# Turning raw rows and applying the first norm's factor behind the projections, in a decoder layer

## What was changed

The raw rows are turned, with `x` itself read at a stride of eight elements as the stationary operand, and the sums of squares run beside. The factor 1/rms comes later: ScalarE's roots stand behind the first block's splits; VectorE forms two diagonal matrices of the factors, and TensorE multiplies them by the unit matrix (two float32 products of 128 columns) behind the first block, which lays the factors along the free axis. Results of kind T are multiplied by that row on VectorE (all of them), results of kind V by a factor per partition on ScalarE (all of them), and the gates' tanh takes half the factor as its scale. The unit matrix is loaded first and without the constants next to it; the small loads are issued behind the third weight block instead of the second; the bias table's product moves from ahead of result 6 to ahead of result 10.

```diff
-            sp.dma_start(x[:, 0, :], a["x"][0, 0:P, :]).then_inc(s_x[0], 16)
-            sp.dma_start(cst[:, 0:C_GE], a["constants"][:, 0:C_GE]).then_inc(s["cst"], 16)
-            sp.dma_start(x[:, 1, :], a["x"][0, P:TOK, :]).then_inc(s_x[1], 16)
+            sp.dma_start(ident, a["constants"][:, C_ID:C_ID + P]).then_inc(s["cst"], 16)
+            for t in range(NT):
+                sp.dma_start(x[:, t, :], a["x"][0, t * P:(t + 1) * P, :]).then_inc(s_x[t], 16)
...
-                if u == 1:
+                if u == 2:
                     small_loads()
...
 # ScalarE
-            root(1, ss[:, 0:1], 1.0 / D, rs[:, 0:1], s["rms"])
...
-            high_part(act, 0, 0)
             for j in range(4):
                 act.wait_ge(s["tr1"], j + 1)
                 for k in (2 * j, 2 * j + 1):
                     last = nc.scalar.activation(hT_hi[:, k, :], bank[4 + j][:, (k % 2) * TOK:(k % 2 + 1) * TOK], ACT.Copy,
                                                 scale=gmix[:, k:k + 1])
                 last.then_inc(s["hTh"], 1)
-                if j < 3:
-                    high_part(act, 0, j + 1)
+                high_part(act, 0, j)
+            act.wait_ge(s["sums"], 1)
+            for t in range(NT):
+                nc.scalar.activation(rs[:, t:t + 1], ss[:, t:t + 1], ACT.Sqrt, bias=eps, scale=1.0 / D).then_inc(s["rms"], 1)
             for half in range(2):
                 high_part(act, 1, half)
+            act.wait_ge(s["norms"], 1)
...
-                    if i % 2 == 0:
+                    if kind == "V":
                         act.wait_ge(s["proj"], i + 1)
...
+                        nc.scalar.activation(vv[:, to[1], V_AT[to[0]]:V_AT[to[0]] + wide], bank[i % 8][:, 0:wide], ACT.Copy,
+                                             scale=rs[:, to[1]:to[1] + 1]).then_inc(s["projA"], 1)
...
-                                     scale=0.5).then_inc(s["tanh"], 1)
+                                     scale=rs_half[:, t:t + 1]).then_inc(s["tanh"], 1)
...
 # VectorE
+            for t in range(NT):
+                dve.wait_ge(s_x[t], 16)
+                last = nc.vector.tensor_tensor_reduce(out=merged[:, t, :], in0=x[:, t, :], in1=x[:, t, :], scale=1.0, scalar=0.0,
+                                                      op0=ALU.mult, op1=ALU.add, accum_out=ss[:, t:t + 1])
+            last.then_inc(s["sums"], 1)
...
+            dve.wait_ge(s["rms"], NT)
+            link(nc.vector.reciprocal(rs[:], rs[:]))
+            nc.vector.tensor_scalar(rs_half, rs[:], 0.5, None, ALU.mult)
+            for t in range(NT):
+                last = nc.vector.tensor_scalar(rs_cols(t), ident, 0.0, rs[:, t:t + 1], ALU.mult, ALU.add)
+            last.then_inc(s["norms"], 1)
             for half in range(2):
                 low_part(dve, nc.vector, 1, half)
+            dve.wait_ge(s["row_norms"], 1)
+            nc.vector.tensor_copy(rs_rows, bank[7][:, 0:TOK]).then_inc(s["row_norms"], 1)
...
-                    if i % 2:
+                    if kind == "T":
...
+                        nc.vector.scalar_tensor_tensor(out=dst, in0=src, scalar=scale, in1=norms,
+                                                       op0=ALU.mult, op1=ALU.mult).then_inc(s["projD"], 1)
-                if u == 0:
+                if u == 2:
                     bias_vectors()
...
 # TensorE
             for t in range(NT):
+                pe.wait_ge(s_x[t], 16)
                 for k in range(KD):
-                    if k % 4 == 0:
-                        pe.wait_ge(s["hk"], t * (1 + k // 4) + 1)
                     c = (k % 2) * TOK + t * P
-                    last = nc.tensor.transpose(bank[4 + k // 2][:, c:c + P], hk[:, t, k, :], ident)
+                    last = nc.tensor.transpose(bank[4 + k // 2][:, c:c + P],
+                                               x[:, t, :].rearrange("p (q k) -> p k q", k=KD)[:, k, :], ident)
...
+            pe.wait_ge(s["norms"], 1)
+            for t in range(NT):
+                last = mm(bank[7][:, t * P:(t + 1) * P], rs_cols(t), ident, start=True, stop=True)
+            last.then_inc(s["row_norms"], 1)
+
             for i in range(ends[0], len(blocks)):
-                if i == 6:
+                if i == 10:
                     pe.wait_ge(s["small"], 16 * 9)
+                    evacuated(pe, 7)
                     mm(bank[7][0:12, 0:MAP], relb[:], onehot[:], start=True, stop=True).then_inc(s["table"], 1)
```

More of the change, by code:

```diff
@@ L261, in hybrid_decoder_layer @@
         dram_vec = nc.dram_tensor("dram_vec", (12, MAP), F32, kind="Internal").ap()
+        rs_half = lam[:, 6:8]
+        rs_cols = lambda t: hk[:, 0, t, :]
+        rs_rows = merged[:, 1, 0:TOK]
         ident = cst[:, C_ID:C_ID + P]
@@ L287, in hybrid_decoder_layer @@
         names = """cst small wr late scratch biasT hk tr1 dvec lamx lame proj projA projD scores sread norm probs
-            maps logs ptps dd pt gate tanh pv oev bsq brms ob oTps oTs br mrg first_half bf x1 piece1 piece2 second_half row_sum queries_two squared
+            maps logs ptps dd pt gate tanh pv oev bsq brms ob oTps oTs br mrg first_half bf x1 piece1 piece2 second_half norms row_norms queries_two squared
             half0 half1 last_half scaled rs h2T parts1 remains parts2 parts3 squared2 total mTps mTh mTl hTh hTl high low wo h2ps lg_ps eg sums e2 asg
@@ L353, in hybrid_decoder_layer, with evacuated @@
         s_over_slot = sem("s_over_slot")
+        def evacuated(eng, i):
+            alike = [j for j, b in enumerate(blocks[:i + 1]) if b[2] == blocks[i][2]]
+            eng.wait_ge(s["projA"] if blocks[i][2] == "V" else s["projD"], len(alike))
         def arrived(eng, unit):
@@ L434, in small_loads @@
                 sp.dma_start(sinks[:], a["swa_sinks"][0].partition_broadcast(P)).then_inc(s["small"], 16)
-                sp.dma_start(cst[:, C_GE:], a["constants"][:, C_GE:]).then_inc(s["tri"], 16)
+                sp.dma_start(cst[:, C_SLOT:], a["constants"][:, C_SLOT:]).then_inc(s["tri"], 16)
             def released(u):
@@ L613, in link @@
                 act.wait_ge(s["chain_a"], chain[0])
-            def root(n, src, scale, dst, done):
-                act.wait_ge(s["sums"], n)
-                nc.scalar.activation(dst, src, ACT.Sqrt, bias=eps, scale=scale).then_inc(done, 1)
             act.wait_ge(s["warm"], 3)
             link(nc.scalar.activation(warm, warm, ACT.Sqrt))
-            root(1, ss[:, 0:1], 1.0 / D, rs[:, 0:1], s["rms"])
[L624 to L627, removed]
-            act.wait_ge(s["cst"], 32)
[L629 to L634, removed]
-            high_part(act, 0, 0)
+            act.wait_ge(s["cst"], 32)
             for j in range(4):
@@ L642, in _ @@
                 last.then_inc(s["hTh"], 1)
-                if j < 3:
-                    high_part(act, 0, j + 1)
+                high_part(act, 0, j)
+            act.wait_ge(s["sums"], 1)
+            for t in range(NT):
+                nc.scalar.activation(rs[:, t:t + 1], ss[:, t:t + 1], ACT.Sqrt, bias=eps, scale=1.0 / D).then_inc(s["rms"], 1)
             for half in range(2):
                 high_part(act, 1, half)
+            act.wait_ge(s["norms"], 1)
             for u in range(6):
                 for i in range(ends[u - 1] if u else 0, ends[u]):
-                    if i % 2 == 0:
+                    unit, col, kind, to, scale = blocks[i]
+                    if kind == "V":
                         act.wait_ge(s["proj"], i + 1)
-                        dst, src, scale = block_out(i)
-                        nc.scalar.activation(dst, src, ACT.Copy, scale=scale).then_inc(s["projA"], 1)
+                        wide = V_WIDE[to[0]]
+                        nc.scalar.activation(vv[:, to[1], V_AT[to[0]]:V_AT[to[0]] + wide], bank[i % 8][:, 0:wide], ACT.Copy,
+                                             scale=rs[:, to[1]:to[1] + 1]).then_inc(s["projA"], 1)
                 for half in range(2 if u < 5 else 0):
@@ L880, in link @@
                 dve.wait_ge(s["chain_d"], chain[0])
-            def normalise(t, ks, done):
-                nc.vector.tensor_scalar(hk[:, t, ks, :], x[:, t, :].rearrange("p (q k) -> p k q", k=KD)[:, ks, :],
-                                        rs[:, t:t + 1], None, ALU.mult).then_inc(done, 1)
             nc.vector.memset(ones_bf[:], 1.0).then_inc(s["bf"], 1)
@@ L915, in _ @@
                 last.then_inc(s["hTl"], 1)
+            dve.wait_ge(s["rms"], NT)
[4 more added lines that the diff above has]
+            last.then_inc(s["norms"], 1)
             for half in range(2):
                 low_part(dve, nc.vector, 1, half)
+            dve.wait_ge(s["row_norms"], 1)
+            nc.vector.tensor_copy(rs_rows, bank[7][:, 0:TOK]).then_inc(s["row_norms"], 1)
+            dve.wait_ge(s["row_norms"], 2)
             def bias_vectors():
@@ L937, in _ @@
             neg_lam = lam[:, 5:6]
[L939 to L944, removed]
             for u in range(6):
                 for i in range(ends[u - 1] if u else 0, ends[u]):
-                    if i % 2:
```

(28 more changed lines are left out.)

## The computation

```python
def rmsnorm(x, g):
    y = x32 * lax.rsqrt(jnp.mean(x32 * x32, axis=-1, keepdims=True) + NORM_EPS)
    return (y * g).astype(x.dtype)

h = rmsnorm(x, g_mix[l])
proj = h @ w_in[l]                  # (256, 1024) @ (1024, 2816): q, k, v of branches A, B, C, D
...
merged = sigmoid(h @ w_gate[l, 0]) * (branches[0] @ w_br[l, 0])
for i in range(1, N_BRANCH):
    merged = merged + sigmoid(h @ w_gate[l, i]) * (branches[i] @ w_br[l, i])
x = x + merged @ w_o[l]
x = x + hierarchical_moe(rmsnorm(x, g_ffn[l]), ...)
return rmsnorm(x, g_final)
```

## Where the time went without the edit

| what | before |
|---|---|
| median of 3 runs | 709.2 us (707.84 to 709.97) |
| profiled execution, its own time | 708.31 us |
| its span | 706.5 us |
| TensorE matmul busy | 681.2 us (96%) |
| VectorE busy | 246.4 us (35%) |
| ScalarE busy | 192.7 us (27%) |
| mean DMA rate | 345 GB/s of 243.57 MB |
| chain that ended last, by engine | PE 73%, DMA 17%, DVE 5%, ACT 2%, issue 2% |

### One profiled run, no edit

The page is one execution under the profiler, slowest core; times in us unless marked ns, Lnnn a source line. Parts: engine busy times, 40 slices in busy tenths (PEclk is TensorE's granted clock), DMA queues, the critical chain, the costliest instruction groups (busy, mean ns, idle before and its releaser), DMA issues.

```text
span 706.5 us, 9936 instructions
## 1 busy us (share of the span) xinstructions
PE 681.2 (96%) x4047; PEld 398.2 (56%) x4047; DVE 246.4 (35%) x528; ACT 192.7 (27%) x305; POOL 5.2 (1%) x9
## 2 busy tenths in 40 slices
PE   9999999999999999999999999999989898998995
PEld 6999887777777864344344344344344343453433
DVE  7563566667677772121121121121121010210212
ACT  6443565588565421110110010010010010100113
POOL 0000000000000000000000000000000000000000
PEclk9999999999999999999999999999999999999998
DMA  8897741383659959999999999999999999999994
GB/s 311 290 274 232 280 138 54 106 298 119 179 160 384 397 250 376 418 428 426 425 428 427 424 428 426 429 427 426 429 429 428 429 429 424 429 423 428 417 397 169
DMA packets 47053, 243.57 MB, mean 345 GB/s; under 512 B 10352, under 2 KB 13608, under 8 KB 33704
## 3 DMA queue, kind: packets, MB, share of 16 engines
q1 hardware_dynamic: 46568, 241.45, 85.7%
q0 software_dynamic: 448, 1.59, 0.7%
HBM read 241.96 MB, written 1.07 MB: 344 GB/s over the span
## 4 chain that ended last, share of the span: by engine, by line
PE 73%; DMA 17%; DVE 5%; ACT 2%; issue 2%; POOLq 0%; SPq 0%; DVEq 0%; ACTq 0%
PE bank L1759 25%; DMA unit<-in_w 17%; PE bank L1822 10%; PE bank L1434 7%; PE bank L1435 7%; PE bank L1436 7%; PE bank L1737 4%; PE bank L1836 2%; DVE low L340 2%; PE bank L1837 1%; PE bank L1416 1%; PE bank L1796 1%; PE bank L1769 1%; ACT prob L679 1%; PE bank L1661 1%
## 5 line engine op out<-in xcount | busy, mean ns | idle before, releaser
L1759 PE MATMUL bank<-unit,xT 128*64 128x512 f32 x1024 | 229.7, 601 | 11.4 <-DMA unit<-in_w 10.4
L1759 PEld LDWEIGHTS bank<-unit,xT 128*64 128x64 f32 x1024 | 75.8, 138 | 150.2 <-issue 144.5
L1822 PE MATMUL bank<-unit,hidT 128*64 128x512 f32 x480 | 106.3, 595 | 0.0
L1434 PE MATMUL bank<-high,hT_hi 128*128 128x512 f32 (+2 forms) x208 | 79.7, 383 | 1.6 <-DVE low L340 1.1
L1435 PE MATMUL bank<-low,hT_hi 128*128 128x512 f32 (+2 forms) x208 | 77.4, 372 | 0.0
L340 DVE TENSOR_TENSOR low<-unit,high 128x2048 fp32r<-128x2048 f32 (+1 forms) x34 | 70.7, 2098 | 10.3 <-ACT high L335 10.2
L1822 PEld LDWEIGHTS bank<-unit,hidT 128*64 128x64 f32 x480 | 33.1, 137 | 61.5 <-issue 60.0
L1436 PE MATMUL bank<-high,hT_lo 128*128 128x512 f32 (+2 forms) x176 | 65.1, 370 | 0.0
L335 ACT ACTIVATE high<-unit 128x2048 fp32r<-128x2048 f32 (+1 forms) x34 | 59.1, 1758 | 14.6 <-DMA unit<-in_w_in 12.0
L1311 DVE TENSOR_TENSOR y_lo<-bank,y_hi 128x512 fp32r<-128x512 f32 x30 | 20.8, 692 | 94.1 <-ACT y_hi L823 94.1
L1737 PEld LDWEIGHTS bank<-pick,hk 128*128 128x128 bf16 x768 | 44.4, 98 | 13.5 <-issue 12.2
(11 more groups left out here) (253 smaller groups left out, 681.4 us busy)
## 6 DMA issues: line engine op xcount, KB each, us to landing
unit<-in_w SPq DMA_DIRECT2D x80, 2048.0 KB, 30.4
unit<-in_w SPq DMA_DIRECT2D x24, 1024.0 KB, 10.9
unit<-in_w_gate SPq DMA_DIRECT2D x8, 2048.0 KB, 9.9
unit<-in_w SPq DMA_DIRECT2D x12, 512.0 KB, 15.8
unit<-in_w_in SPq DMA_DIRECT2D x2, 2048.0 KB, 18.0
unit<-in_w_o SPq DMA_DIRECT2D x2, 2048.0 KB, 10.6
unit<-in_w_in SPq DMA_DIRECT2D x6, 512.0 KB, 7.6
unit<-in_w_in SPq DMA_DIRECT2D x3, 1024.0 KB, 12.1
```

Of the source, the lines that this page charges most:

```text
L1434: mm(dst, a_hi, b_hi, start=first, stop=False)
L1759: last = mm(bank[4 + w][g * CAP:(g + 1) * CAP, :], xT[:, k, g * CAP:(g + 1) * CAP], rhs, start=(k == 0), stop=(k == KD - 1))
L1822: last = mm(bank[6 + n][g * CAP:(g + 1) * CAP, :], hidT[:, c, g * CAP:(g + 1) * CAP], rhs[:, c, n * BANK:(n + 1) * BANK], start=(c == 0), ...
```

## Forecast, written ahead of the run

TensorE was taken to bound the kernel where the change acts; 1.2 + 0.5 = 1.7 us on 709.2 gave 710.9 us, 8 in 10 between 709.2 and 713.2 (faster 0.10, same 0.52, slower 0.38).

## Timing with the edit

Change in run time: +0.35%.

| what | before | after |
|---|---|---|
| median of 9 runs | 709.08 us (707.84 to 710.05) | 711.35 us (710.75 to 713.39) |
| ratio | 1 | 1.0035, 95% interval 1.0027 to 1.0043 |
| span of the profiled execution | 706.5 us | 708.9 us |

The kernel became slower by 2.3 us in the medians and by 2.4 us in the two profiled spans, and the two traces show where. First the chain that ended last of the kernel after, from 0 to 80 us (start us, us, what); its lines of L1400, L1453 and L1476 answer to the earlier trace rows.

What follows compares the result with a forecast made beforehand.

Steps and rivals of the forecast that it cites:

- two terms on TensorE's path: At TensorE's start: the first high part made later, 1.2 us, and two products for the norm's factors, 0.5 us; together 1.7 us.
- ScalarE's order: First projection: ScalarE splits the first weight piece behind the first turned rows, so the high part comes later; 1.2 us.
- The row of factors: TensorE's path at the start: two float32 products of 128 columns are added, about 0.5 us.
- VectorE's evacuations have slack: VectorE's evacuations of results: longer by some 0.06 us each by estimate, but with slack, so nothing was added.
- 0.06 us longer: VectorE's evacuations of results: the estimated extra time of each one after the change.
- Nothing absorbs it later: After the start: buffers come free by TensorE's progress, so the expert loads start later by the same 1.7 us.
- Taking the norm out frees no time: Ahead of the turns: the first norm, complete at 7.06 us, hides behind dummies until 8.46 us; removing it frees no TensorE time.
- way to 713.1 us: The turns: 16 stationary loads at a stride of eight, 141 ns each, might take double, adding 2.2 us.

## Review

### Why the prediction was right, and what it left out

The prediction gave 710.9 us, 1.7 us more than before, from two terms on TensorE's path; 711.35 us was measured, 2.3 us more by the medians and 1.0035 times before (1.0027 to 1.0043). The main cause of the measured outcome is that three pieces of work were put in TensorE's way in the first 80 us: the first weight piece's high part, made later by ScalarE (1.37 us), the two products that lay out the row of factors (0.45 us), and the last result of the projections, which now waits in VectorE's queue (0.77 us). With all three taken away and the rest of the change kept, the kernel took 708.79 us, 0.9996 times before (0.9987 to 1.0005). The prediction had the first two; the third it took for nothing. Lengths of the path are counted below from the end of the 23 dummy matmuls at the start.

- **ScalarE's order, forecast 1.2 us: 1.37 us.** The prediction expected TensorE to wait for the first high part, made behind the turned rows and not ahead of them. Its rows add up to 0.85 us for the high part and 0.15 us for the low part behind it, 1.0 us, and it put 1.2 us. In the trace TensorE waits 0.95 us for the one and 0.19 us for the other, and the matmuls next to the waits take some 0.2 us longer; from the end of the dummies to the end of the first block (23.78 us after, 22.75 us before) the path is 15.66 us long against 14.29. With the old order alone put back, the path to the issue of the gate's weights at 160 us was 1.24 us shorter in one profile, and 1.38 us in a second one without its fall of the granted clock, which cost 1.6 us. The medians showed less (710.94 and 711.11 us): 14 of those 23 executions have a mean granted clock of 0.989 or 0.990, like the profile with the fall, and the nine others have a median of 709.64 us.
- **The row of factors, forecast 0.5 us: 0.45 us.** The prediction worked it out from the bias table's product of 384 columns in 0.74 us; in the trace the two products take 0.45 us. They were not taken away alone.
- **"VectorE's evacuations have slack": this step failed, and cost 0.77 us.** The last result before the first gate frees the bank that the gate writes. Before, ScalarE evacuated it at 74.74 us, as it came; now that all turned results go to VectorE, it stands behind the two low parts of the gate's weights, 4.49 us of work, and one more evacuation, and TensorE waits 0.70 us. The prediction gave no reason for the slack; VectorE's mean load (35% busy before) does not show it, and what counts is what stands ahead in its queue at that moment. With this one result back on ScalarE the wait was gone, the path was 0.77 us shorter without a fall of the clock that this profile has, and the kernel took 710.25 us. The estimate that such an evacuation takes 0.06 us longer did not hold either: 0.42 us with or without the second operand.
- **A term too small to see, 0.1 us:** the tanh with a factor per partition takes 0.69 us in the chain where it took 0.60, and stands in it once, near 145 us. The Trainium skill, "ScalarE: Activation LUTs", section "What ACT_TABLE_LOAD costs", says that each operand read per partition adds about 93 ns; this trace agrees (0.69 against 0.60 us).
- **The dummies ended 0.34 us sooner** in the profile after (8.12 against 8.46 us), which no part of the change explains.

The rows of the kernel before on which the third and the fourth of these rest:

```profile
74.74 0.38 ACT L653 ACTIVATE qk_cd<-bank 128x256 f32<-128x256 f32 x1 [1.72 <-PE bank L1436]
75.67 0.42 DVE L954 TENSOR_SCALAR qk_cd<-bank 128x256 f32<-128x256 f32 x1
...
143.69 0.60 ACT sig L735
```

and of the kernel after, beside the last result's 77.27 us above:

```profile
145.93 0.69 ACT sig L730
```

Sum of the two profiles: 1.37 + 0.45 + 0.77 + 0.1 - 0.34 = 2.35 us, against 2.34 us at 160 us and 2.4 us in the spans. So the mechanism of the two terms was right and the sum was 1.0 us short of the 2.7 us that the path grew by; in the two profiles the dummies hid a third of that, which is luck.

"Nothing absorbs it later" held: the distance of the two kernels is 2.34 us at the gate's last weights, 2.35 us at the run of expert weights and 2.34 us at the output. "Taking the norm out frees no time" held where the dummies end late, as in the profile before (8.46 us). In a profile of the kernel before with ScalarE's new order alone, the dummies ended at 7.55 us, and there the old order of the norm did make the turns wait, by some 0.4 us.

The prediction's way to 713.1 us, turns slowed by rows read at a stride as the stationary side, came in part: a weight load of strided rows took 192 ns and not 141, but it runs beside the matmuls, and eight turns took 0.89 us in the chain where they took 0.87. The Trainium skill, "SBUF — State Buffer", section "Door 1: The DMA port swizzle", says that reads which go to another line of 16 bytes each time pay for it; the trace agrees for these loads (192 against 141 ns), a third more and not the double that the prediction feared. The order of the transfers, put back alone, left the time where it was (711.64 us).

### What to carry to other kernels

When work is moved between engines, follow each piece into the queue that it lands in and look at what stands ahead of it when its reader comes; a low busy share says nothing of that. Work that hides behind a fixed filler (here the dummy matmuls) is free already, and taking it out gains only if the filler goes, too. Where one long engine sets the path, count each new wait on it in full, and compare traces from a common event, so that scatter ahead of it drops out. Where a median moves by less than the path does, look at the granted clock of each execution: here a median fell by 0.4 us where the path had become 1.2 us shorter, and 14 of the 23 executions had a lower mean clock than the kernel compared with.

### What was not expected of the hardware

- The 23 dummies at the start took from 6.50 to 7.81 us in eight profiles, with the granted clock read as 1.00 throughout. The start of a kernel alone scatters by 1.3 us, as much as the largest term in question here. The pace of the dummies makes it: they follow each other at 0.43 us at first and at about 0.22 us later, and the pace changes near 5.7 us in the profile of before, near 4.9 us in that of after and near 3.9 us in the one with 6.50 us.
- Near 152 us, behind waits of 0.91 and 0.38 us between the branches, the granted clock fell to a mean of 0.57 over 4 us in two of the eight profiles, and the matmuls stepped by 0.43 us, not 0.23; each time this cost 1.5 to 1.6 us. The other six profiles have the same waits and no fall, those of before and after among them. A mean clock of 0.990, as in these two, is on record for 11 of 46 executions of the kernel before, too; where it fell in them was not seen.
